# Expert output rows go to a DRAM table by indirect DMA instead of back to their tokens by matrix products

**Trace summary.** How to read it: one execution, slowest core, us unless ns; L and a number is a source line. 1 busy time by engine, 2 the same in 40 slices (tenths; PEclk the granted TensorE clock), 3 DMA queues, 4 the chain that set the end, 5 groups by cost and what they waited for, 6 DMA issues and landing times.

```text
span 605.1 us, 8634 instructions
## 1 busy us (share of the span) xinstructions
PE 555.8 (92%) x3240; PEld 403.9 (67%) x3240; DVE 309.8 (51%) x503; ACT 179.2 (30%) x295; POOL 173.8 (29%) x87
## 2 busy tenths in 40 slices
PE   6989987499669999999889999999999999999992
PEld 4889986499659999999855537364553737364431
DVE  3999999869957454331672133214141332314316
ACT  6443434224216433453232211121211121121123
POOL 2855884435607667636030000000000000000002
PEclk8999997699969999999979999999999999999997
DMA  9852543404322534537295969799897979794902
GB/s 275 243 177 95 195 137 101 133 24 137 102 87 88 174 118 144 168 123 296 81 426 208 422 266 429 299 425 370 356 402 320 427 291 426 303 386 160 395 3 87
DMA packets 51634, 140.68 MB, mean 232 GB/s; under 512 B 3744, under 2 KB 38255, under 8 KB 39295
## 3 DMA queue, kind: packets, MB, share of 16 engines
q1 hardware_dynamic: 51287, 140.30, 61.0%
q10 hardware_dynamic: 320, 0.01, 0.0%
HBM read 138.54 MB, written 2.14 MB: 232 GB/s over the span
## 4 chain that ended last, share of the span: by engine, by line
PE 69%; DVE 19%; issue 7%; ACT 2%; DMA 1%; DVEq 1%; SPq 0%; ACTq 0%
PE bank L795 18%; PE bank L825 9%; PE bank L841 7%; PE bank L772 6%; PE bank L560 6%; PE bank L561 6%; PE bank L562 6%; DVE cacc L1334 5%; DVE merged L1363 2%; PE bank L696 2%; PE bank L866 1%; PE bank L697 1%; PE bank L698 1%; DVE invc L1258 1%; DMA g1b<-in_norm_g 1%
## 5 line engine op out<-in xcount | busy, mean ns | idle before, releaser
L464 POOL TENSOR_TENSOR wl<-raw,wh 128x1024 fp32r<-128x1024 f32 (+1 forms) x56 | 158.7, 2855 | 119.6 <-ACT wh L991 109.5
L560 PE MATMUL bank<-xh,wh 128*128 128x320 f32 x384 | 122.4, 319 | 0.8 <-POOL wl L464 0.8
L561 PE MATMUL bank<-xl,wh 128*128 128x320 f32 x384 | 119.8, 312 | 0.0
L562 PE MATMUL bank<-xh,wl 128*128 128x320 f32 x384 | 119.7, 312 | 0.0
L795 PE MATMUL bank<-wgu,xgT 128*64 128x512 f32 x512 | 112.8, 594 | 0.0
L506 POOL TENSOR_TENSOR x_tok<-x_tok,gfb 128x512 f32<-128x512 f32 (+1 forms) x2 | 3.3, 1656 | 288.4 <-ACT x_tok L1218 288.4
L795 PEld LDWEIGHTS bank<-wgu,xgT 128*64 128x64 f32 x512 | 36.1, 137 | 69.4 <-issue 68.5
L560 PEld LDWEIGHTS bank<-xh,wh 128*128 128x128 f32 x384 | 73.6, 192 | 2.7 <-POOL wl L464 1.1
L561 PEld LDWEIGHTS bank<-xl,wh 128*128 128x128 f32 x384 | 73.6, 192 | 0.6 <-issue 0.4
L562 PEld LDWEIGHTS bank<-xh,wl 128*128 128x128 f32 x384 | 73.3, 191 | 0.0
L1334 DVE SCALAR_TENSOR_TENSOR cacc<-cext,prm,cacc 128x256 f32<-128x256 f32 x120 | 71.5, 669 | 0.0
(11 more groups left out here) (233 smaller groups left out, 787.4 us busy)
## 6 DMA issues: line engine op xcount, KB each, us to landing
wgu<-in_w_gate SPq DMA_DIRECT2D x32, 1024.0 KB, 8.9
wgu<-in_w_up SPq DMA_DIRECT2D x32, 1024.0 KB, 11.0
wd<-in_w_down SPq DMA_DIRECT2D x32, 1024.0 KB, 11.3
raw<-in_w_in SPq DMA_DIRECT2D x23, 1024.0 KB, 5.3
raw<-in_w_branch SPq DMA_DIRECT2D x16, 256.0 KB, 5.5
raw<-in_w_out SPq DMA_DIRECT2D x4, 1024.0 KB, 4.9
x_tok<-in_x_prompt SPq DMA_DIRECT2D x2, 512.0 KB, 3.8
raw<-in_w_in SPq DMA_DIRECT2D x2, 512.0 KB, 8.3
```

Source lines behind the costliest of these rows:

```text
L464: g.tensor_tensor(wl[q][:, rows, :], raw[q][:, rows, :], wh[q][:, rows, :].bitcast(F32), ALU.subtract).then_inc(sem("lo_done"), 1)
L560: mm(out, w_h, mh(m0 + k), start=(k == 0), stop=False)
L561: mm(out, w_h, ml(m0 + k), start=False, stop=False)
L562: last = mm(out, w_l, mh(m0 + k), start=False, stop=(k == kn - 1))
```

**Starting point.**

| | us |
|---|---|
| median of 3 runs (lowest to highest) | 610.12 (608.46 to 611.41) |
| the profiled execution's own time | 607.07 |
| its span in the trace | 605.1 |
| TensorE busy | 555.8 (92%) |
| VectorE busy | 309.8 (51%) |
| ScalarE busy | 179.2 (30%) |
| GpSimd busy | 173.8 (29%) |
| bytes moved, mean rate over the span | 140.68 MB, 232 GB/s |

**Task.**

```python
h = h + mix                                    # token mixer
xn = rmsnorm(h, norm2_g)
# router: the best group, in it the two best experts; cw = their weights, 0 elsewhere
for g in range(N_GROUPS):
    ha = jnp.einsum('nd,edf->nef', x2, w_gate[sl])
    hb = jnp.einsum('nd,edf->nef', x2, w_up[sl])
    hh = jax.nn.silu(ha) * hb * cw[:, g, :, None]
    out = out + jnp.einsum('nef,efd->nd', hh, w_down[sl])
y = rmsnorm(h + out, final_g)
```

**Patch.** For the first seven turns the slots' rows are copied out of PSUM to `y_out` (ScalarE one half, VectorE the other) and GpSimd sends each pair's 128 rows by an indirect DMA to the DRAM table `choice_rows`, which has one row for each token and choice and was filled with zeros earlier. The row number of a slot comes from the same small product that gives its weight; an empty slot gets a number outside the table and is left out. After the last of these the table is read back in six transfers into `chosen` (in the place of weight buffers), and VectorE adds it to `x_tok`. The last turn goes back by products as before. The loops over turns on four engines are unrolled.

```diff
+    choice_rows = nc.dram_tensor("choice_rows", (2 * T, D), F32).ap()
...
+    zero_rows = pa("zero_rows", [P, D // 2])
...
+    with nc.sbuf_tensor("y_out", [P, 2, D], F32) as y_out:
...
+    slot_row = pb("slot_row", [P, SCATTERED], I32)
...
+    chosen = [[wgu[0][c][:, t // 2, :, :].rearrange("p k f -> p (k f)")[:, (t % 2) * D:(t % 2 + 1) * D] for t in range(NT)]
+              for c in range(2)]
...
+                sp.wait_ge(sem("zero_set"), 1)
+                for m in range(2 * T // P):
+                    for half in range(2):
+                        sp.dma_start(choice_rows[m * P:(m + 1) * P, half * 512:(half + 1) * 512],
+                                     zero_rows[:, :]).then_inc(sem("rows_zero"), 16)
...
+        for i in range(QUADS - 1):
             load_quad(i)
-        load_quad(QUADS - 2)
         sp.wait_ge(sem("dn_mm"), PAIRS - 2)
         load_down(PAIRS - 1, 1)
+
+        sp.wait_ge(sem("gu_mm"), PAIRS - 1)
+        for m in range(2):
+            sp.wait_ge(sem(f"rows_out{m}"), 16 * (SCATTERED // 2))
+        for c in range(2):
+            for t, (t0, n) in enumerate(TILES):
+                sp.dma_start(chosen[c][t][0:n, :], choice_rows[c * T + t0:c * T + t0 + n, :]).then_inc(sem(f"rows_back{c}"), 16)
...
+        def rows_to_tokens(p, s):
+
+            pool.wait_ge(sem("ya_done"), p + 1)
+            pool.wait_ge(sem("yb_done"), p + 1)
+            pool.wait_ge(sem("cw_ev"), p // 2 + 1)
+            g.indirect_dma_start(out=choice_rows[:, :],
+                                 out_offset=bass.IndirectOffsetOnAxis(ap=slot_row[:, p:p + 1], axis=0),
+                                 in_=y_out[:, s, :], in_offset=None, bounds_check=2 * T - 1,
+                                 oob_is_err=False).then_inc(sem(f"rows_out{s}"), 16)
+
+        pool.wait_ge(sem("rows_zero"), 32 * (2 * T // P))
+        for p in range(SCATTERED):
+            rows_to_tokens(p, p % 2)
...
-            if not (isinstance(i, int) and i < 3):
-                pe.wait_ge(sem("sc_add"), i * 6 - 12)
...
-        def back(i, after):
-
-            pe.wait_ge(sem("yl_done"), i * 4 + 2)
-            pe.wait_ge(sem("st_ev"), i * 2 + 2)
-
-            def part(u, m):
-                t, half = BACK[u]
-                t0, n = TILES[t]
-                for y, first in ((yh, True), (yl, False)):
-                    last = mm(ring[BACK_BANK[u]][0:n, :], slot_tok[:, m, t0:t0 + n],
-                              y[:, m, half * 512:(half + 1) * 512],
-                              start=(m == 0 and first), stop=(m == 1 and not first))
-                return last
-
-            for u in range(3):
-                if after == "rows":
-                    pe.wait_ge(sem("xg_done"), i * 4 + (10 + u))
-                part(u, 0)
-            pe.wait_ge(sem("yl_done"), i * 4 + 4)
-            for u in range(6):
-                if u >= 3:
-                    pe.wait_ge(sem("sc_add"), i * 6 + (u - 2))
-                    part(u, 0)
-                part(u, 1).then_inc(sem("sc_mm"), 1)
-
-        def turn_slots(i):
-
-            pe.wait_ge(sem("gs_built"), i + 1)
+        def turn_slots():
+
+            pe.wait_ge(sem("xg_done"), QUADS * 4)
             for m in range(2):
-                if isinstance(i, int) and i == 0:
-                    pe.wait_ge(sem("xg_done"), 4 + 2 + m)
-                else:
-                    pe.wait_ge(sem("sc_add"), i * 6 + (m - 2))
                 for t, (t0, n) in enumerate(TILES):
                     last = tr(ring[TURN_BANK[m]][:, t0:t0 + n],
-                              onehot_s[0:n, t, 2 * m:2 * m + 2, :].rearrange("p e c -> p (e c)").bitcast(F32),
+                              onehot[0:n, t, 2 * m:2 * m + 2, :].rearrange("p e c -> p (e c)").bitcast(F32),
                               ident[0:n, 0:n])
                 last.then_inc(sem("st_mm"), 1)
...
+                turn_slots()
             if first:
                 pe.wait_ge(sem("flag_ready"), 1)
-            if end:
-                turn_slots(i)
...
+        def y_first(p, s):
+
+            act.wait_ge(sem("dn_mm"), p + 1)
+            if p >= 2:
+                act.wait_ge(sem(f"rows_out{s}"), 16 * (p // 2))
+            f(y_out[:, s, 0:512], psY[0][:, :], ACT.Copy).then_inc(sem("ya_done"), 1)
...
+                y_first(i * 2, 0)
...
+            v.tensor_tensor(rtmp[:, :, :], oh[0][:, :, :], wide(row_no[:, 0, :], NE), ALU.mult)
+            op(v.tensor_tensor(rtmp2[:, :, :], oh[1][:, :, :], wide(row_no[:, 1, :], NE), ALU.mult))
+            v.tensor_tensor(cwr[:, :, 2, :], rtmp[:, :, :], rtmp2[:, :, :], ALU.add).then_inc(sem("cwr_done"), 1)
...
+            if i < QUADS - 1:
+                v.tensor_scalar(slot_row[0:64, 2 * i:2 * i + 2], w2[0:64, :, 2, 0], float(NO_ROW), None, ALU.add)
+                v.tensor_scalar(slot_row[64:128, 2 * i:2 * i + 2], w2[64:128, :, 2, 1], float(NO_ROW), None, ALU.add)
...
+        def y_second(p, s):
+
+            dve.wait_ge(sem("dn_mm"), p + 1)
+            if p >= 2:
+                dve.wait_ge(sem(f"rows_out{s}"), 16 * (p // 2))
+            v.tensor_copy(y_out[:, s, 512:D], psY[1][:, :]).then_inc(sem("yb_done"), 1)
...
+        def add_chosen(c):
+
+            dve.wait_ge(sem(f"rows_back{c}"), 16 * NT)
+            if c:
+                dve.wait_ge(sem("rows_add"), NT)
+            for t, (_, n) in enumerate(TILES):
+                v.tensor_tensor(x_tok[0:n, t, :], x_tok[0:n, t, :], chosen[c][t][0:n, :], ALU.add).then_inc(sem("rows_add"), 1)
...
+            else:
+                y_low(i * 2, 0)
...
+        add_chosen(0)
+        add_chosen(1)
+        dve.wait_ge(sem("rows_add"), 2 * NT)
```

More of the change, by code:

```diff
@@ L53 @@
 QS = QE * CAP
+SCATTERED = PAIRS - 2
+NO_ROW = 2048
 CH = 256
@@ L180, in build @@
     with nc.sbuf_tensor("xn2", [P, NT, KT, P], F32) as xn2:
+        pass
+    with nc.sbuf_tensor("y_out", [P, 2, D], F32) as y_out:
         pass
@@ L205, in build @@
     cwt = pb("cwt", [P, NT, NE])
-    cwr = pb("cwr", [P, NT, 2, NE], F32R)
+    cwr = pb("cwr", [P, NT, 3, NE], F32R)
+    row_no = pb("row_no", [P, 2, NT])
+    rtmp2 = pb("rtmp2", [P, NT, NE])
+    slot_row = pb("slot_row", [P, SCATTERED], I32)
     cwo = pb("cwo", [P, NT, NE])
@@ L215, in build @@
     onehot = pb("onehot", [P, NT, QE, CAP], F32R)
-    onehot_s = pb("onehot_s", [P, NT, QE, CAP], F32R)
     slot_tok = pb("slot_tok", [P, 2, T], F32R)
@@ L395, in load_quad @@
             load_pair(i * 2 + 2, 0)
-            if not (isinstance(i, int) and i == 0):
+            if i:
                 sp.wait_ge(sem("dn_mm"), i * 2)
@@ L399, in load_quad @@
             sp.wait_ge(sem("gu_mm"), i * 2 + 2)
-            if isinstance(i, int) and i == QUADS - 2:
+            if i == QUADS - 2:
                 sp.wait_ge(sem("dn_mm"), i * 2 + 1)
@@ L403, in load_quad @@
             load_pair(i * 2 + 3, 1)
-            if not isinstance(i, int):
+            if 0 < i < QUADS - 2:
                 sp.wait_ge(sem("dn_mm"), i * 2 + 1)
                 load_down(i * 2 + 2, 0)
-        load_quad(0)
-        with sp.Fori(1, QUADS - 2) as i:
+        for i in range(QUADS - 1):
             load_quad(i)
-        load_quad(QUADS - 2)
         sp.wait_ge(sem("dn_mm"), PAIRS - 2)
         load_down(PAIRS - 1, 1)
+        sp.wait_ge(sem("gu_mm"), PAIRS - 1)
[4 more added lines that the diff above has]
+                sp.dma_start(chosen[c][t][0:n, :], choice_rows[c * T + t0:c * T + t0 + n, :]).then_inc(sem(f"rows_back{c}"), 16)
         sp.wait_ge(sem("flag_ready"), 1)
@@ L468, in _ @@
         lo(1, 1, KT)
+        g.memset(zero_rows[:, :], 0.0).then_inc(sem("zero_set"), 1)
         pool.wait_ge(sem("small_in"), 16 * N_SMALL)
@@ L495, in _ @@
                allow_small_or_imprecise_dtypes=True)
+        for c in range(2):
+            g.iota(row_no[:, c, :], pattern=[[P, NT]], base=c * T - NO_ROW, channel_multiplier=1,
+                   allow_small_or_imprecise_dtypes=True)
         g.memset(lgt[:, :, :], 0.0).then_inc(sem("moe_const"), 1)
@@ L776, in weights_in @@
         def weights_in(i):
-            pe.wait_ge(sem("cwr_done"), 2)
+            pe.wait_ge(sem("cwr_done"), 3)
             for m in range(2):
@@ L781, in weights_in @@
                     slots = onehot[0:n, t, 2 * m:2 * m + 2, :].rearrange("p e c -> p (e c)")
-                    last = mm(psT[:, 256 + 4 * m:260 + 4 * m].rearrange("p (w e) -> p w e", w=2), slots,
-                              cwr[0:n, t, :, bass.ds(i * QE + 2 * m, 2)],
+                    last = mm(psT[:, 256 + 6 * m:262 + 6 * m].rearrange("p (w e) -> p w e", w=3), slots,
+                              cwr[0:n, t, :, i * QE + 2 * m:i * QE + 2 * m + 2],
                               start=(t == 0), stop=(t == NT - 1))
@@ L818, in down @@
             wdp = wd2 if isinstance(p, int) and p == 2 else wd[s]
-            if not (isinstance(p, int) and p == 0):
-                pe.wait_ge(sem("yl_done"), p * 2)
+            if p == PAIRS - 1:
+                pe.wait_ge(sem("yl_done"), 2)
+            elif p:
```

(88 more changed lines are left out.)

**Estimate beforehand.** TensorE bounds the expert stage before; after the change the weight stream does, so 36 of 49 us saved stay. 610 minus 36 plus 5 given back (tail, zeroing, router, unrolling) makes about 579 us, range 566 to 600.

**Outcome.** Faster: a run takes 3.8% less time than it did.

| | before | changed |
|---|---|---|
| median, us | 609.29 (608.14 to 611.41) | 585.90 (585.27 to 588.13) |
| the profiled execution's own time, us | 607.07 | 588.13 |
| its span in the trace, us | 605.1 | 586.4 |
| TensorE busy, us | 555.8 | 519.3 |
| bytes moved, MB | 140.68 | 148.41 |

The ratio is 0.962, with a 95% interval of 0.958 to 0.966: 23.4 us or 3.8% less. The profiled execution is the longest of the changed kernel's four, so its times of day may run 2 to 3 us late.

The account below looks back on a forecast made before the run.

Parts of the forecast that it names:

- TensorE bounded the expert stage, and 49 us of it were on the path: Expert stage: TensorE runs without a gap, 34.16 us per turn; the change takes about 49 us off the path.
- The weight stream becomes the bound, at about 29.5 us per turn plus 0.8 for scatters: Middle turns: 12.58 MB of weights need about 29.5 us, scatters at most 0.8 us, against about 27.2 us of TensorE.
- The weights land near 544 us, the last down ends near 553, so 36 of 49 us stay: End of expert stage: 188 us of stream counted from about 356 us; last down near 553 where it was 589.5.
- The read-back takes 6 us behind the last weights: Tail: the 2.6 MB read back queue behind the last weights, 6 us.
- About 4 us of the tail shows, 1 to 2 us of zeroing, router and unrolling: Costs given back: about 4 us from read-back and six additions; 1 to 2 us from zeroing, longer router, unrolled streams.
- The strongest way to the other side: Turns: slow scatters free the output buffer late, delaying ScalarE and VectorE; about 625 us; any slower outcome had chance 0.09.
- TensorE could lose its full clock when it waits: Expert stage: TensorE could lose its full clock once it waits for weights; no size or own chance given.

**Why the prediction was right in direction and somewhat too low.**

The main cause of the outcome: taking the products back and the mask transposes out of seven turns removes 49 us of TensorE's path, and about half of that is given back, because the DMA engines become the limit. They run at 421 GB/s without a gap from 385 to 525 us (369 before), with TensorE waiting; and the return's own transfers, scatters and read-back, go through those same engines.

The measured ladder, each step by what was left out:

| kernel | us |
|---|---|
| before | 608.5 to 609.3 |
| no return of seven turns, down loads halved | 562.85 |
| no return of seven turns, all weights loaded | 572.67 |
| the same with zeroing, read-back and additions, no scatters | 579.50 |
| the changed kernel | 585.90 |

So the weight stream keeps back 9.8 us; zeroing, read-back and additions 6.8; scatters 6.4. The last two depend on the full stream: with the down loads halved in the changed kernel (568.78 us), the whole return costs 5.9 us and not 13.2.

- *TensorE bounded the expert stage, and 49 us of it were on the path.* Right. With the return gone and the stream shortened, 45.7 us showed. Shortening the stream in the kernel before changed nothing (ratio 1.002), while TensorE stayed without a gap.
- *The weight stream becomes the bound, at about 29.5 us per turn plus 0.8 for scatters.* Right. The forecast is 30.3 us per turn with scatters and 29.5 without. Four turns in the middle of the stage took a mean of 31.0 us in the changed kernel, 29.4 without any return and also without the scatters alone, and 27.3 with the down loads halved (one trace of each). Halving those loads took the changed kernel from 585.9 to 568.8 us and its waits ahead of gate/up from 13.4 to 1.6 us.
- *The weights land near 544 us, the last down ends near 553, so 36 of 49 us stay.* The mis-sized step. The weights landed near 552 us, the last gate/up began only at 548.5, the last down ended at 564.2, and 25 us stayed. The forecast took 426 GB/s with no gap. The run held 421 (2 us over 77.6 MB); the stream that it counts began 1.5 us later, at 357.6 us, and filled the DMA engines only from about 359.2; it ran at 279 GB/s from 526 to 531 us (1.7 us lost), where the last pair's load stood in SyncE's queue behind a wait for a down product; and the scatters took 6.5 us where the forecast allowed 6. After that the last gate/up took 8.65 us for 6.87, at a lower granted clock.
- *The read-back takes 6 us behind the last weights.* Too small: it took 12.7 us, at a mean of 202 GB/s. The forecast used the weights' rate for all traffic. The windows of the changed kernel at the end (TensorE busy first, then the other engines, granted clock, DMA share, GB/s):

```profile
552.00:558.00 6.00, 6.00 (x29) 2.33 (x25) 0.39 (x1) 0.39 (x1) 0.00 (x0) 1.00 0.98 262
558.00:564.70 6.70, 5.76 (x26) 2.29 (x24) 4.05 (x6) 2.53 (x4) 0.00 (x0) 1.00 0.60 148
564.70:570.00 5.30, 0.00 (x0) 0.00 (x0) 4.13 (x5) 0.15 (x1) 0.00 (x0) 0.88 0.00 0
570.00:576.20 6.20, 6.04 (x14) 3.83 (x14) 4.10 (x7) 3.63 (x10) 0.00 (x0) 0.55 0.00 0
```

  For six microseconds the DMA engines are 98% busy and move 262 GB/s. TensorE ends its last down at 564.2 us and then stands for 5.8 us, while VectorE still adds; the products after that run at a granted clock of 0.55.
- *About 4 us of the tail shows, 1 to 2 us of zeroing, router and unrolling.* The tail is 4 to 7 us by the runs, 5.8 us of wait and 2.2 of slower last products by the trace; the start of the turns was 2.7 us late.
- *The strongest way to the other side: slow scatters hold up ScalarE and VectorE through the output buffer.* It did not happen. A scatter landed in 5.1 to 9.2 us, a pair comes every 15.5, and cutting the stream removed the waits with the scatters in place. The price that was set on this way, 625 us, does not follow from its own terms: 3 us more than the saving in each of 14 pairs is 42 us more than before, about 652 us.
- *TensorE could lose its full clock when it waits.* It did in part. The gate/up products took 119.3 us where they took 112.8. The page's granted clock is a mean of the two levels, 1.2 and 2.4 GHz; it fell after some of the waits of 2.8 to 4 us and not after others (8.78 us for the product after a wait of 2.83, 7.09 after one of 2.85). In the turns a slower product probably shortens the next wait for the stream, so that most of this cost is hidden; no run separates it.

The trace sums up: 605.1, less 49, plus 19.2 of new waits (13.4 and 5.8), 6.5 of slower gate/up, 2.2 of slower end and 2.7 of later start makes 586.7 us; the span is 586.4. These are differences of two single executions, the first among the shortest of its kernel and the second the longest of its own.

**What to carry to other kernels.**

When an engine is taken off its path, compare the next resource's need per turn with the new length: here 12.58 MB at 421 GB/s, 29.9 us, against 27.2 us of TensorE, so of 7 us removed per turn at most about 4 could show. (The first two full turns of the changed kernel did take 27.3 us; the loads were then still ahead of TensorE.) If the removed work is replaced by transfers, count their time on the engines that have just become the limit, and count transfers queued behind the last loads as tail. A read-back of finished rows would be worth placing ahead of the last weights in the queue; that was not tried.

**What the runs showed of the hardware.**

- The read of the 2.62 MB table in rows of 4 KB moved 202 GB/s (2.56 MB in 12.7 us) with the DMA engines mostly busy, where the weights, in rows of 8 KB, had moved 421. Two lines of the DMA view of the changed kernel, 552 to 564.7 us:

```profile
DMA  8788999996999999989998999999466511101000
...
DMA packets 717, 2.56 MB, mean 202 GB/s; under 512 B 99, under 2 KB 99, under 8 KB 711
```

  The same read was faster in two other runs, and still below the weights. The first line is of the kernel without scatters, 546 to 556 us, the second of the changed kernel with the down loads halved, 535 to 543.5 us:

```profile
DMA packets 725, 2.58 MB, mean 258 GB/s; under 512 B 103, under 2 KB 103, under 8 KB 718
```

```profile
DMA packets 729, 2.61 MB, mean 307 GB/s; under 512 B 96, under 2 KB 96, under 8 KB 728
```

  In the second the read was issued at 533.8 us, as soon as the last scatter had landed, and it was the fastest of the three. So the scatters' writes shortly before the read do not explain the low rate. Rows of 4 KB alone do not either, as the scatters wrote such rows at 370 GB/s. What does, the runs leave open.
- Fourteen indirect transfers of 128 rows moved 2.41 MB (at 4 KB a row at most 588 rows, where the forecast took 560) and took 6.5 us of all sixteen engines, 370 GB/s. On GpSimd each took 0.97 to 1.22 us, and the turns waited for none of them.
- In all six profiles of the changed kernel and its variants the turns began 1.2 to 4.6 us later than in the profile of the kernel before. Of this, 1.1 to 3.5 us are already there when the products for the router begin, with and without the zeroing of the table, and the router itself took 16.1 us before and after, so neither is the cause; in the run without scatters, 2.7 of its 4.6 us come from the first `rows_in` products, which took 7.63 us for 4.95. The kernel before and the same with halved down loads were profiled in executions near the shortest of theirs (607.07 and 606.3 us, of 606 to 612), so a part of the delay may be spread between executions. What else differs ahead of the turns (unrolled instruction streams, other places in memory) was not separated.
